# First two weight units in halves, x in four parts, and two banks open at once

## The edit

x comes in four parts instead of two, and the first two weight units in halves between them, with no wait on the queue; unit 5 is asked for ahead of the memory. Twelve matmuls of ones by ones are put in front of the first product. TensorE opens two banks and takes the first half of unit 0, the first half of unit 1, then the second halves. The sum of squares of x comes behind three units instead of two. The low parts of units 1 to 6 are shared between GpSimd and VectorE (VectorE makes a quarter of unit 1 and half of units 2 to 6, besides the whole first halves of units 0 and 1). ScalarE makes the three sigmoids behind units 0, 2 and 5 of its order instead of 1, 4 and 6, the first ahead of the squares of the memory; the memory's gains move behind unit 4.

```diff
-FILL = {("pt", 4): 4, ("up", 0, 0): 23}
+FILL = {("in", Z_ORDER[0]): 12, ("pt", 4): 4, ("up", 0, 0): 23}
-SUM_X_AT = 2
+SUM_X_AT = 3
-SHARED = 2
+POOL_COLS = {0: (HALF, BLOCK), 1: (HALF, BLOCK * 3 // 4), 2: (0, HALF), 3: (0, HALF), 4: (0, HALF), 5: (0, HALF), 6: (0, HALF)}
+SHARED = [1, 2, 3, 4, 5, 6]
-GATE_AT, MAPS_AT, POOLED_AT, SCONV_AT = (1, 4, 6), 10, (10, 12), 15
+MEM_GAIN_AT = 4
+GATE_AT, MAPS_AT, POOLED_AT, SCONV_AT = (0, 2, 5), 10, (10, 12), 15
@@ sync
-            load(0)
-            sp.dma_start(x_gained[:, 0:X_HALF], x[:, 0:X_HALF]).then_inc(x_in[0], 16)
-            sp.dma_start(x_gained[:, X_HALF:X_GAINS + KD * W], x[:, X_HALF:X_GAINS + KD * W]).then_inc(x_in[1], 16)
-            sp.wait_ge(x_in[0], 16)
-            load(1)
+            load_half(0, 0)
+            load_x(0)
+            load_x(1)
+            load_half(1, 0)
+            load_half(0, 1)
+            load_x(2)
+            load_x(3)
+            load_half(1, 1)
             load(2)
-            sp.wait_ge(x_in[1], 16)
             sp.dma_start(par_const[:, :], par).then_inc(par_in, 16)
-            for u in range(3, 5):
+            for u in range(3, 6):
                 load(u)
@@ scalar
             tables(LN_SET)
-            weights_hi(0)
-            for k in range(KD):
-                ...
-                hi("x", hs[:, 0, k, :], xs[:, k, :], x_gain[:, k:k + 1])
-            weights_hi(1)
+            half_hi(0, 0)
+            x_hi(0, KD // 2)
+            half_hi(1, 0)
+            half_hi(0, 1)
+            x_hi(KD // 2, KD)
+            half_hi(1, 1)
+            for k in range(KD):
+                if k in (2, 5):
+                    weights_hi(2 + k // 5)
+                x_square(k)
...
                 if n == 0:
+                    following("in", Z_ORDER[1])
                     sc.wait_ge(par_in, 16)
                     root_guess("sum_x", D, W)
-                    following("in", Z_ORDER[1])
                     tables(ACT.Sigmoid)
                     following("in", Z_ORDER[2])
+                if n in GATE_AT:
+                    ...
+                    nc.scalar.activation(gate, gate, ACT.Sigmoid).then_inc(gate_out, 1)
+                if n == 0:
                     mem_square(0)
                     mem_square(1)
@@ vector
-            second_half(0)
-            ve.wait_ge(x_in[0], 16)
-            for k in range(KD):
-                lo("x", k, ...)
-            second_half(1)
+            weights_lo(0, 0, HALF, half_made, 1, half_lo)
+            x_lo(0, KD // 2)
+            weights_lo(1, 0, HALF, half_made, 2, half_lo)
+            x_lo(KD // 2, KD)
+            shared(1)
             for k in range(1, KD - 1):
+                if k in (2, 5):
+                    shared(2 + k // 5)
                 ...
+            shared(4)
             rsqrt(factor[:, :], "sum_x", D, W)
...
             for j in range(NC_):
                 gated_values(j)
+                if j < 2:
+                    shared(5 + j)
@@ tensor
+            first_two = [(("in", c), z_first(c)) for c in Z_ORDER[:2]]
+            banks = [filled(job, open_bank(job)) for job, _ in first_two]
+            for half in range(2):
+                for u, (job, f) in enumerate(first_two):
+                    ...
+                    for k in range(half * KD // 2, (half + 1) * KD // 2):
+                        if u == 0:
+                            pe.wait_ge(lo_ready["x"], k + 1)
+                        ins = products(banks[u][:, 0:W - f], block_of(unit, k), cut(halves(hs), every, k, slice(f, W)), k == 0, k == KD - 1)
```

More of the change, by code:

```diff
@@ L79 @@
 X_GAINS = -(-KD // LINE) * LINE
-X_HALF = X_GAINS + KD // 2 * W
+X_PARTS = 4
+X_CUTS = [0] + [X_GAINS + KD * W * i // X_PARTS for i in range(1, X_PARTS + 1)]
 NPARC = -(-(NPAR + NCONST) // LINE) * LINE
@@ L99 @@
 SUM_AT = 4
-SUM_X_AT = 2
+SUM_X_AT = 3
 SUM_ATT_AT = 6
-SHARED = 2
+HALF = BLOCK // 2
+POOL_COLS = {0: (HALF, BLOCK), 1: (HALF, BLOCK * 3 // 4), 2: (0, HALF), 3: (0, HALF), 4: (0, HALF), 5: (0, HALF), 6: (0, HALF)}
+SHARED = [1, 2, 3, 4, 5, 6]
 SUM_MEM_AT = 15
@@ L264, in gain @@
             return parv[:, PAR_AT[name] + c:PAR_AT[name] + c + 1]
-        x_in = [sem(f"x_in{i}") for i in range(2)]
+        x_in = [sem(f"x_in{i}") for i in range(X_PARTS)]
+        half_in, half_made, half_lo = [sem(f"half_in{u}") for u in range(2)], sem("half_made"), sem("half_lo")
         par_in, maps_in, mem_in = sem("par_in"), sem("maps_in"), sem("mem_in")
@@ L365, in load @@
                     sp.wait_ge(lo_done, u - RAWS + 1)
-                    if u - RAWS < SHARED:
-                        sp.wait_ge(shared_lo, u - RAWS + 1)
+                    if u - RAWS in SHARED:
+                        sp.wait_ge(shared_lo, SHARED.index(u - RAWS) + 1)
+                    if u - RAWS < 2:
+                        sp.wait_ge(half_lo, u - RAWS + 1)
                 kind, *n = UNITS[u]
@@ L377, in load, with load_half, load_x @@
                 sp.dma_start(raw[:, u % RAWS, :], src).then_inc(raw_in[u % RAWS], 16)
-            load(0)
-            sp.dma_start(x_gained[:, 0:X_HALF], x[:, 0:X_HALF]).then_inc(x_in[0], 16)
-            sp.dma_start(x_gained[:, X_HALF:X_GAINS + KD * W], x[:, X_HALF:X_GAINS + KD * W]).then_inc(x_in[1], 16)
-            sp.wait_ge(x_in[0], 16)
-            load(1)
+            def load_half(u, i):
+                cols = slice(i * HALF, (i + 1) * HALF)
+                sp.dma_start(raw[:, u, cols], w_in[UNITS[u][1]][:, cols]).then_inc(raw_in[u] if i else half_in[u], 16)
+            def load_x(i):
+                cols = slice(X_CUTS[i], X_CUTS[i + 1])
+                sp.dma_start(x_gained[:, cols], x[:, cols]).then_inc(x_in[i], 16)
+            load_half(0, 0)
[6 more added lines that the diff above has]
+            load_half(1, 1)
             load(2)
-            sp.wait_ge(x_in[1], 16)
             sp.dma_start(par_const[:, :], par).then_inc(par_in, 16)
-            for u in range(3, 5):
+            for u in range(3, 6):
                 load(u)
@@ L390, in _ @@
             sp.dma_start(maps_raw[:, :], maps).then_inc(maps_in, 16)
-            for u in range(5, len(UNITS)):
+            for u in range(6, len(UNITS)):
                 load(u)
@@ L407, in _ @@
                 pool.wait_ge(hi_done, u + 1)
-                n = BLOCK // 2 if u < SHARED else BLOCK
-                nc.gpsimd.tensor_tensor(pair[:, u % PAIRS, 1, 0:n], raw[:, u % RAWS, 0:n], pair[:, u % PAIRS, 0, 0:n].bitcast(F32),
+                cols = slice(*POOL_COLS.get(u, (0, BLOCK)))
+                nc.gpsimd.tensor_tensor(pair[:, u % PAIRS, 1, cols], raw[:, u % RAWS, cols], pair[:, u % PAIRS, 0, cols].bitcast(F32),
                                         ALU.subtract).then_inc(lo_done, 1)
@@ L464, in root_guess, with half_hi, x_hi, x_square @@
                                      bias=constv[:, C_EXP:C_EXP + 1]).then_inc(guess_ready, 1)
-            tables(LN_SET)
-            weights_hi(0)
-            for k in range(KD):
-                if k % (KD // 2) == 0:
-                    sc.wait_ge(x_in[k // (KD // 2)], 16)
-                hi("x", hs[:, 0, k, :], xs[:, k, :], x_gain[:, k:k + 1])
-            weights_hi(1)
-            for k in range(KD):
+            def half_hi(u, i):
+                sc.wait_ge(raw_in[u] if i else half_in[u], 16)
+                cols = slice(i * HALF, (i + 1) * HALF)
+                nc.scalar.activation(pair[:, u, 0, cols], raw[:, u, cols], ACT.Copy).then_inc(hi_done if i else half_made, 1)
+            def x_hi(first, last):
+                for k in range(first, last):
+                    if k % (KD // X_PARTS) == 0:
+                        sc.wait_ge(x_in[k // (KD // X_PARTS)], 16)
+                    hi("x", hs[:, 0, k, :], xs[:, k, :], x_gain[:, k:k + 1])
+            def x_square(k):
                 if 3 <= k < KD - 1:
@@ L478, in _ @@
                 nc.scalar.activation(dst, xs[:, k, :], ACT.Square).then_inc(x_squared, 1)
-                if k == 2:
-                    weights_hi(2)
+            tables(LN_SET)
+            half_hi(0, 0)
[8 more added lines that the diff above has]
+                x_square(k)
             def mem_square(k):
@@ L488, in mem_square, with mem_gain @@
                 nc.scalar.activation(squares[:, k % 4, 0:M], mem_raw[:, k, :], ACT.Square).then_inc(mem_squared, 1)
+            def mem_gain(k):
                 sc.wait_ge(mem_squared, k + 1)
@@ L500, in _ @@
             for n, c in enumerate(Z_ORDER):
-                if n not in (1, 2):
+                if n > 2:
                     following("in", c)
                 if n == 0:
+                    following("in", Z_ORDER[1])
                     sc.wait_ge(par_in, 16)
                     root_guess("sum_x", D, W)
-                    following("in", Z_ORDER[1])
                     tables(ACT.Sigmoid)
                     following("in", Z_ORDER[2])
+                if n in GATE_AT:
+                    j = GATE_AT.index(n)
+                    sc.wait_ge(gate_in, j + 1)
```

(49 more changed lines are left out.)

## The computation

```python
mem_n = rms_norm(mem, mem_norm)
h = rms_norm(x, mix_pre_norm)
z = h @ w_in                               # 1024 x 2176: 17 units of 1024 x 128
zp, za, zg, zb, zc, zx = split(z)
ya = pool_mixer(zp, maps, scale)
yb = conformer_conv(za, zg, ...)           # v = za * sigmoid(zg); 31 causal taps; layer norm; silu
yc = short_gated_conv(zb, zc, zx, ...)
x = x + rms_norm(concat(ya, yb, yc) @ w_out, mix_post_norm)
# then cross-attention into mem_n and a gated conv FFN, each with rms norms
```

## Where the time went without the edit

| | before |
|---|---|
| time, median of 3 runs | 421.21 us (421.01 to 421.21) |
| profiled execution, its own time | 421.46 us |
| its span, slowest core (all cores) | 418.9 us (416.7 to 418.9) |
| TensorE busy (PE) | 394.6 us, 94% |
| VectorE (DVE) busy | 216.9 us, 52% |
| ScalarE (ACT) busy | 247.5 us, 59% |
| GpSimd (POOL) busy | 303.6 us, 72% |

### One profiled run, no edit

The page is one execution under the profiler, slowest core; times in us unless marked ns, Lnnn a source line. Parts: engine busy times, 40 slices in busy tenths (PEclk is TensorE's granted clock), DMA queues, the critical chain, the costliest instruction groups (busy, mean ns, idle before and its releaser), DMA issues.

```text
span 418.9 us, 7453 instructions; the slowest of 8 cores (416.7 to 418.9 us)
## 1 busy us (share of the span) xinstructions
PE 394.6 (94%) x2848; PEld 372.5 (89%) x2848; DVE 216.9 (52%) x552; ACT 247.5 (59%) x433; POOL 303.6 (72%) x144
## 2 busy tenths in 40 slices
PE   0999989989999999999999999999999999999994
PEld 0899889988899899989999899999999999888882
DVE  1529999978521862672148745545555447100006
ACT  3779636344696486572846885656666555633423
POOL 2469999997559389322872998888888884999830
PEclk9999999999999999999999999999999999999998
DMA  6997565786527547512470686666666664677002
GB/s 163 264 328 247 153 167 177 199 217 198 152 81 204 168 107 216 181 52 52 105 220 30 203 227 190 186 194 164 196 181 176 197 165 137 160 229 215 0 0 102
DMA packets 19187, 69.14 MB, mean 165 GB/s; under 512 B 2128, under 2 KB 2384, under 8 KB 19024
## 3 DMA queue, kind: packets, MB, share of 16 engines
q1 hardware_dynamic: 19152, 68.67, 57.2%
HBM read 67.62 MB, written 1.05 MB: 164 GB/s over the span
## 4 chain that ended last, share of the span: by engine, by line
PE 73%; DVE 15%; DMA 5%; ACT 3%; issue 2%; SPq 1%; DVEq 0%
PE bank L1211 23%; PE bank L1212 23%; PE bank L1213 23%; DVE bank L851 6%; DMA raw<-w_in 3%; DMA x_gained<-x 2%; PE bank L1198 1%; ACT pair L442 1%; DVE hs L805 1%; PE bank L1244 1%; PE bank L1330 1%; DVE bank L939 1%; DVE ys L1020 1%; DVE bank L895 1%; DVE split L803 1%
## 5 line engine op out<-in xcount | busy, mean ns | idle before, releaser
L409 POOL TENSOR_TENSOR pair<-raw,pair 128x1024 fp32r<-128x1024 f32 (+1 forms) x123 | 292.6, 2396 | 95.1 <-ACT pair L442 94.8
L442 ACT ACTIVATE pair<-raw 128x1024 fp32r<-128x1024 f32 x123 | 129.7, 1058 | 101.4 <-PE bank L1213 93.9
L1211 PE MATMUL bank<-hs,pair 128*128 128x258 f32 (+3 forms) x552 | 159.8, 289 | 15.8 <-DVE hs L805 11.0
L1212 PE MATMUL bank<-hs,pair 128*128 128x258 f32 (+3 forms) x552 | 158.2, 287 | 0.0
L1213 PE MATMUL bank<-hs,pair 128*128 128x258 f32 (+3 forms) x552 | 157.6, 286 | 0.0
L1211 PEld LDWEIGHTS bank<-hs,pair 128*128 128x128 f32 x552 | 105.5, 191 | 18.0 <-issue 11.4
L1212 PEld LDWEIGHTS bank<-hs,pair 128*128 128x128 f32 x552 | 105.6, 191 | 0.1
L1213 PEld LDWEIGHTS bank<-hs,pair 128*128 128x128 f32 x552 | 105.6, 191 | 0.0
L1211 PE MATMUL bank<-split,pair 128*128 128x258 f32 (+1 forms) x192 | 54.5, 284 | 1.8 <-DVE split L803 1.8
L1213 PE MATMUL bank<-split,pair 128*128 128x258 f32 (+1 forms) x192 | 54.3, 283 | 0.0
L1212 PE MATMUL bank<-split,pair 128*128 128x258 f32 (+1 forms) x192 | 54.1, 282 | 0.0
(11 more groups left out here) (129 smaller groups left out, 409.7 us busy)
## 6 DMA issues: line engine op xcount, KB each, us to landing
raw<-w_up SPq DMA_DIRECT2D x44, 512.0 KB, 4.0
raw<-w_down SPq DMA_DIRECT2D x22, 512.0 KB, 4.0
raw<-w_in SPq DMA_DIRECT2D x17, 512.0 KB, 8.9
raw<-wk SPq DMA_DIRECT2D x8, 512.0 KB, 3.7
raw<-wv SPq DMA_DIRECT2D x8, 512.0 KB, 3.9
raw<-w_out SPq DMA_DIRECT2D x8, 512.0 KB, 4.8
raw<-wq SPq DMA_DIRECT2D x8, 512.0 KB, 4.4
raw<-wo SPq DMA_DIRECT2D x8, 512.0 KB, 4.6
```

The lines of the kernel that those rows point to most:

```text
L409: nc.gpsimd.tensor_tensor(pair[:, u % PAIRS, 1, 0:n], raw[:, u % RAWS, 0:n], pair[:, u % PAIRS, 0, 0:n].bitcast(F32), ALU.subtract).then_i ...
L442: nc.scalar.activation(pair[:, u % PAIRS, 0, :], raw[:, u % RAWS, :], ACT.Copy).then_inc(hi_done, 1)
L1211: nc.tensor.matmul(dst, sh, mh, start=first, stop=False)
L1212: nc.tensor.matmul(dst, sh, ml, start=False, stop=False)
```

## Timing with the edit

Slower: a run takes 3.4% more time than it did.

The changed kernel took 435.21 us (median of 4 executions, 434.85 to 435.54), the kernel before 421.21 us: ratio 1.034, 95% interval 1.0324 to 1.0357. The forecast was 416.9 us. One thing has to be known to read the number: in each of the four executions at least four cores ran at a mean granted TensorE clock of 0.92 to 0.93 of full speed, and in the profiled one, where all eight did, the clock was held at 0.81 for a long stretch. Such cores took 430.9 to 433.8 us, the others, at a mean clock of 0.99, took 418.2 to 421.0 us in the same executions, and the time is that of the slowest core.

A forecast was written before the change was run, and what follows sets the result against it. TensorE, busy for 94% of the span, was taken as the bound; 421.2 less 3.3 us from the earlier start and 1.0 from a shorter GpSimd wait gave 416.9 us, range 415.2 to 419.2.

The forecast's parts named there:

- keeps pace with the earlier TensorE: VectorE, nearly always busy from 40 to 88 us, was to lose most of a 6.19 us wait and so keep up.
- VectorE's saved wait for the first sigmoid: On VectorE: most of its 6.19 us wait was to go, against 1.4 us of low parts added behind it.
- its sentence on a slower kernel: Halves arrive apart, TensorE falls to the halved rate, VectorE's extra low parts delay later work: 422.5 us; slower by over 0.2%: 0.07.
- The first product: At the start: four parts of x and half units let it start near 7 us instead of 10.29.
- two units were done: At the start, limited by data: both first units done at 15 to 15.5 us.
- the third started: Third unit: weights land near 14 us; with 1.06 and 1.78 us for its parts it is ready at 16.9 us.
- The lead over the kernel before at this point: At the third unit: ready at 16.9 us against two units done at 20.23 before, so TensorE is 3.3 us ahead.
- The ones in front: 12 ones-matmuls, 2.7 us or about 5.3 at the halved rate, fill the wait for x, leaving products the faster rate.
- The wait of 1.49 us for unit 5: TensorE's wait for GpSimd at 32.38 us should shrink by about 1 us, as VectorE takes half of that unit.

## Afterwards

### Why the prediction was wrong

**The main cause of the measured 14 us (435.21 against 421.21) is the clock, held at 0.81 from 44 to 49 us until 206 to 209 us.** It is worth about 12 of them. The changed kernel, run again unedited at a later time, had nearly the same start, the same wait of 3.6 us at unit 6 and no 0.81, and took 423.3 us beside 421.3 for the kernel before. The two traces of it part only behind 48 us:

| the changed kernel, slowest core | clock held at 0.81 | not held |
|---|---|---|
| column sums of the memory norm start | 66.9 us | 67.1 us |
| column sums behind the out projection start | 142.4 us | 137.1 us |
| span | 433.5 us | 421.4 us |
| matmuls between 60 and 200 us | 926 | 1,008 |

In the first measurement itself the cores that were not held took 418.2 to 421.0 us, those that were held 430.9 to 433.8. The prediction had no term for this: its sum took the clock of the kernel before, a mean of 0.992 to 0.999, as given for the whole span.

What brings the 0.81 on stays open. The fuller start is not enough: with everything of the change but VectorE's share of unit 6 the kernel took 418.1 us at a clock of 1.00 from 20 us on. A long wait is not enough: the kernel before, with one wait of 3.3 us put in, took 424.1 us and never went to 0.81. Both together are not enough either, by the 423.3 us above. Nor is either of them needed. On one more chip the kernel before took 439.6 us at a mean clock of 0.83 to 0.93, and with one wait put in it was at 0.81 on all cores by 30 us, ahead of that wait. On the two chips where the kernel before takes 421 us, single executions were held too: two of 26 of the kernel before (437.6 and 457.3 us), one of eight of the changed kernel (437.1 us) and three of ten with the wait filled (431.8 to 459.2 us). So the chip and the moment have a large part in it. But in the first measurement the held clock came in all four executions of the changed kernel and in none of the four of the kernel before, and whether the change made it likelier on that chip is not shown. The Trainium skill, page "TensorE: Matmul & The Clock Gate", section "Seeing it yourself", tells of a peak-current limiter that takes a whole die to 13/16 of the clock once three of its cores run dense matmuls. The level agrees, 0.81. The rest does not as stated: on two chips all eight cores ran dense matmuls at 1.00 in most executions, and in one execution of the first measurement two cores of each die were held and their two neighbours were not.

**The step of the prediction that failed each time the change ran is that VectorE "keeps pace with the earlier TensorE".** The prediction set VectorE's saved wait for the first sigmoid against 1.4 us of low parts added behind it, and took it for enough that the sum was positive. The saving came, 6.19 us of wait became 0.27. What mattered was where one of those low parts stands: TensorE needed VectorE's half of unit 6 at 32.5 us, VectorE began it at 33.2 behind a chunk of gated values and taps, and it took 2.8 us instead of 0.7, because GpSimd had begun a whole unit at that moment. TensorE waited 3.6 us where it had waited for nothing before. By an estimate from these rows, the late start alone would have made a wait of about 1.3 us (33.16 + 0.69 less 32.5), and the stretched operation added 2.1. The Trainium skill, page "GPSIMD Engine Reference", section "Specifications", says that GpSimd shares its SBUF interfaces with VectorE, and that they contend when VectorE reads two inputs from SBUF; the trace agrees with 2.82 us against 0.69, and with 0.48 us kept by the taps, which have one input elsewhere. With that unit's low part whole on GpSimd the wait was 1.1 us, on GpSimd, and the time 418.06 us against 420.72, ratio 0.9932 (0.9911 to 0.9953).

**The wait cost more than itself.** Behind 3.6 us of idleness the granted clock was 0.50, the lower of its two levels (1.2 of 2.4 GHz), for 3.3 to 6.8 us, 6.8 on the slowest core. Filling the wait with useless ones-matmuls, so that no product starts earlier, took the changed kernel from 423.32 to 421.05 us: 2.3 us were the half clock alone. The prediction had this mechanism in its sentence on a slower kernel, with 422.5 us and between the halves of the first two units. It came, but at unit 6 and for another reason, so it is luck that 422.5 lies near the 423.3 us measured without the hold. The same thing happened in small at the place that the sentence named: on two cores, with waits of 0.3 to 1.9 us between the halves, the clock was at 0.50 for a few microseconds between 14 and 18 us. It cost little there: one of them and a core that kept its clock came to their second halves together, at 13.44 and 13.45 us, and ended the third unit at 21.4 and 21.3 us.

**What held.** The first product started at 6.6 us (forecast: near 7), two units were done at 16.9 us on the slowest core (forecast 15 to 15.5), and the third started at 17.5 (forecast 16.9; 18.5 when the changed kernel ran again). The lead over the kernel before at this point was 1.8 to 2.7 us, not 3.3. The ones in front were given a part in this, and none shows in the time: without them the changed kernel took 423.63 us, with them 423.32. The wait of 1.49 us for unit 5 became 0.86, a gain of 0.6 where 1.0 was forecast, as VectorE's half of that unit was also stretched, to 1.41 us.

The sum as the runs give it, by the ratios to the kernel before: without the long wait the change is worth 2.9 us (4.3 forecast). The wait takes back 2.1 (from 0.9932 of the time to 0.9983, measured on two chips, with intervals of 0.9 and 0.4 us either way), and the half clock behind it 2.3 (from 0.9983 to 1.0038), which leaves a loss of 1.6 us; by the medians, 423.3 against 421.3, it is 2.0. The hold at 0.81 adds 12.

### What to carry to other kernels

When work is shared between two engines, check for every piece where it stands in its engine's order against the moment when it is needed, and not only the two sums of load; one piece of 0.7 us, late and stretched, undid a change worth 2.9 us. A wait of TensorE has to be priced with the half clock that may follow, here 2.3 us on top of a wait of 3.6 us; shorter waits, of 1 to 2 us, brought it on some cores as well. And where all eight cores run dense matmuls, read the granted clock of both kernels and of every core first: a difference of 3% may be a held clock and not the change, and only more executions, on a second chip too, tell.

### What the runs showed of the hardware

- Two elementwise operations that read both inputs from SBUF, on VectorE and GpSimd, hold each other up by whole operations. In the changed kernel VectorE's 128 x 512 subtraction took 0.69 us alone, 1.41 and 2.82 when GpSimd had started first, and ended 0.5 us behind GpSimd's each time. GpSimd's took 1.28 us when VectorE did not hold it up and 1.78 when VectorE had started 0.05 us ahead, and the kernel before has the same 1.78.
- The clock of 0.50 comes late: in the changed kernel TensorE idled from 32.5 to 36.1 us, and the clock fell at about 35.2 us on the slowest core; on other cores it fell only after products were running again (from 35.7 us on core 7, where it fell at 37.3).
- A long idle stretch did not always bring it, and a shorter one did once. One core kept 1.00 behind 3.33 us of idleness (kernel before with a wait put in) and one behind 3.58 us (changed kernel without the ones in front). In the kernel before, core 4 idled once behind its start, for 1.92 us up to 31.28, and was at 0.50 from about 32.6 to 36.0 us.
- The stretches of the page give 1.00 for the first 20 us of the kernel before, although its first unit ran at half the rate (5.9 us against 3.28). The spacing of the matmuls is what shows the rate there.
- Chips differ by 4% on one and the same kernel: 420.7, 421.3 and 439.6 us for the kernel before, the last at a mean granted clock of 0.83 to 0.93.
